# Two gate evaluations moved one step earlier on ScalarE, with the next weight split right behind each

### Which function is being tuned?

```python
def second_block(x, mem, norm_g, w_in, ...):
    h = rms_norm(x, norm_g[l])
    proj = jnp.einsum('bsd,de->bse', h, w_in[l])
    u_a, g_a, q_b, k_b, v_b, f_b, g_b, q_m, g_m = split_cols(proj)
    y_a = pool_mixer(u_a, w_pool[l], pool_scale[l])
    ...
    y_b = from_heads(fox_attention(q, k, v, logf))      # 8 heads, causal, 4 blocks of 128 queries
    ...
    y_m = from_heads(memory_attention(q_mh, k_m, v_m))  # 4 heads, 256 memory tokens
    mixed = jnp.concatenate([y_a * jax.nn.silu(g_a),
                             y_b * jax.nn.silu(g_b),
                             y_m * jax.nn.silu(g_m)], axis=-1)
    x = x + jnp.einsum('bse,ed->bsd', mixed, w_out[l])
```

### What does the change do?

`gate` now ends with the split that used to follow it. For j = 0 and 1 the order of ScalarE's instructions stays as it was. `gate(2)` moves from step 14 to step 13 and `gate(3)` from step 17 to step 16, and their splits (chunks `N_OUT` and `N_OUT + 1`), which stood in steps 15 and 18, come with them. No work is added or removed.

```diff
@@ -1429,6 +1429,7 @@
                 act.activation(SG[:, (2, 3, 0, 1)[j]], bk(6), ACT.Silu)
                 act.activation(second, bk(7), ACT.Copy if j < 2 else ACT.Silu).then_inc(sg_made, 1)
                 act.preload_act_table_set("natural_log_exp_and_others")
+                split_next(E_CHUNK[j])
 
             def forget_rows_of(j):
 
@@ -1490,15 +1491,10 @@
                     act.dma_start(WP[:, :, :], w_pool).then_inc(pool_w_loaded, 16)
                 if u in (5, 9):
                     gate((u - 5) // 4, PU[:, (u - 5) // 4])
-                    split_next(E_CHUNK[(u - 5) // 4])
-                if u == 14:
+                if u == 13:
                     gate(2, SG[:, 4])
-                if u == 15:
-                    split_next(E_CHUNK[2])
-                if u == 17:
+                if u == 16:
                     gate(3, SG[:, 5])
-                if u == 18:
-                    split_next(E_CHUNK[3])
             for j in range(4):
                 split_next(N_OUT + j)
             for m in range(KB):
```

### What does the profiler show before the change?

How to read it: one execution, slowest core, us unless ns; L and a number is a source line. 1 busy time by engine, 2 the same in 40 slices (tenths; PEclk the granted TensorE clock), 3 DMA queues, 4 the chain that set the end, 5 groups by cost and what they waited for, 6 DMA issues and landing times.

```text
span 1566.8 us, 21697 instructions
## 1 busy us (share of the span) xinstructions
PE 1510.8 (96%) x8236; PEld 1265.1 (81%) x8236; DVE 877.0 (56%) x1282; ACT 618.0 (39%) x774; POOL 544.5 (35%) x408
## 2 busy tenths in 40 slices
PE   7999999999999999999997999999999999999999
PEld 5888888798888888889775898888888897777667
DVE  7778687466665651026686376665640175465741
ACT  3555455244222332235555253222322255554540
POOL 3000002244554545451311515555545444522222
PEclk9999999999999999999999999999999999999999
DMA  7511221232222222232210213222232312322111
GB/s 224 133 55 55 63 73 54 81 135 81 86 102 99 89 107 82 105 108 81 85 52 27 81 55 108 84 104 93 95 108 80 108 67 83 133 81 71 68 54 54
DMA packets 22293, 137.21 MB, mean 88 GB/s; under 512 B 2456, under 2 KB 4808, under 8 KB 6992
## 3 DMA queue, kind: packets, MB, share of 16 engines
q1 hardware_dynamic: 16992, 124.79, 22.9%
q10 hardware_dynamic: 5232, 11.45, 2.9%
HBM read 132.02 MB, written 4.21 MB: 87 GB/s over the span
## 4 chain that ended last, share of the span: by engine, by line
PE 58%; issue 29%; POOL 6%; DVE 3%; ACT 1%; DVEq 1%; DMA 0%; ACTq 0%; POOLq 0%; SPq 0%
PE pair L415 18%; PE pair L416 18%; PE pair L417 18%; POOL WL L371 4%; POOL WL L380 3%; PE pair L978 1%; PE pair L965 1%; ACT WH L1085 1%; PE pair L897 1%; PE pair L955 1%; DMA RAW<-stream 0%; DVE H L1705 0%; DVE SY L1710 0%; DVEq L1738 0%; DVE PL L2043 0%
## 5 line engine op out<-in xcount | busy, mean ns | idle before, releaser
L371 POOL TENSOR_TENSOR WL<-RAW,WH 128x512 fp32r<-128x512 f32 x268 | 367.3, 1403 | 461.7 <-ACT WH L1085 461.7
L415 PE MATMUL pair<-AH,WH 128*128 128x512 f32 (+1 forms) x1240 | 472.9, 381 | 15.8 <-POOL WL L371 11.6
L417 PE MATMUL pair<-AH,WL 128*128 128x512 f32 (+1 forms) x1240 | 462.9, 373 | 0.0
L416 PE MATMUL pair<-AL,WH 128*128 128x512 f32 (+1 forms) x1240 | 462.8, 373 | 0.0
L1085 ACT ACTIVATE WH<-RAW 128x2048 fp32r<-128x2048 f32 x115 | 219.8, 1913 | 503.0 <-PE pair L417 477.1
L380 POOL TENSOR_TENSOR WL<-RAW,WH 128x512 fp32r<-128x512 f32 x136 | 177.1, 1334 | 541.5 <-ACT WH L1085 541.5
L415 PEld LDWEIGHTS pair<-AH,WH 128*128 128x128 f32 x1240 | 233.6, 188 | 62.0 <-POOL WL L371 11.6
L417 PEld LDWEIGHTS pair<-AH,WL 128*128 128x128 f32 x1240 | 233.4, 188 | 41.8
L416 PEld LDWEIGHTS pair<-AL,WH 128*128 128x128 f32 x1240 | 233.7, 188 | 40.8 <-issue 1.9
L415 PE MATMUL pair<-GH,WH 128*128 (+2 forms) x416 | 150.3, 361 | 0.8 <-POOL WL L380 0.8
L1850 DVE TENSOR_SCALAR CA<-pair,PAR 128x512 f32<-128x512 f32 x88 | 67.3, 806 | 148.1 <-PE pair L417 144.8
(11 more groups left out here) (234 smaller groups left out, 2036.1 us busy)
## 6 DMA issues: line engine op xcount, KB each, us to landing
RAW<-stream SPq DMA_DIRECT2D x115, 1024.0 KB, 4.9
H<-x_t SPq DMA_DIRECT2D x2, 1024.0 KB, 7.0
bias_rows<-ROWS ACTq DMA_DIRECT2D x1, 2048.0 KB, 24.6
H<-x_t SPq DMA_DIRECT2D x1, 2048.0 KB, 7.4
BIAS<-bias_rows ACTq DMA_DIRECT2D x1, 2048.0 KB, 7.9
FBC<-forget_rows ACTq DMA_DIRECT2D x4, 512.0 KB, 3.8
out<-H ACTq DMA_DIRECT2D x8, 256.0 KB, 2.0
CON<-consts ACTq DMA_DIRECT2D x1, 513.5 KB, 4.6
```

The costliest lines, as they stand in the source:

```text
L371: pool.tensor_tensor(WL[w][:, part], RAW[raw][:, part], WH[w][:, part].bitcast(F32), ALU.subtract).then_inc(w_lo, 1)
L415: pe.matmul(out_, wh, xh, start=start, stop=False, skip_group_check=shared)
L416: pe.matmul(out_, wh, xl, start=False, stop=False, skip_group_check=shared)
L417: return pe.matmul(out_, wl, xh, start=False, stop=stop, skip_group_check=shared)
```

### What were the times without the change?

| | |
|---|---|
| median of 3 executions | 1569.03 us (1568.55 to 1569.8) |
| profiled execution, its own time | 1568.55 us |
| its span | 1566.8 us |
| TensorE matmul busy | 1510.8 us (96%) |
| VectorE busy | 877.0 us (56%) |
| ScalarE busy | 618.0 us (39%) |
| GpSimd busy | 544.5 us (35%) |
| mean granted TensorE clock | 0.995 |
| chain that ended last | PE 58%, issue 29%, POOL 6%, DVE 3%, ACT 1% |

### Faster or slower?

The edit cost 0.6% of the run time.

| | before | after |
|---|---|---|
| median | 1569.36 us (5 executions, 1568.55 to 1570.24) | 1579.33 us (5 executions, 1577.26 to 1579.58) |
| profiled execution, its own time | 1568.55 us | 1578.94 us |
| its span | 1566.8 us | 1577.1 us |
| mean granted TensorE clock | 0.995 | 0.990 |

The ratio after to before is 1.006, with a 95% interval of 1.0046 to 1.0074: slower by 10 us.

A forecast was written before the change was run, and what follows sets the result against it. The prediction took TensorE to bound this stage. Its terms, 3.1 us at gate 2, 1.5 at gate 3 and 2.4 for the clock, summed to 7.0 us, giving 1576.0 us, range 1572.8 to 1578.2.

The forecast's parts named there:

- Nothing is gained by having the output chunks' splits earlier: Splits of the two output chunks: nothing in the trace waits for them, so having them earlier brings nothing.
- The exponential stands behind gate and split: ScalarE at gates 2 and 3: projection wait, two SiLUs, table load and split precede an exponential; 5.9 us pass at gate 1.
- 3.1 us at gate 2 and 1.5 us at gate 3: Transposes of unit 15 start at 1490.3 instead of 1487.13, those of unit 18 near 1510.8 instead of 1509.31; both delays stay.
- 2.4 us for a fall of the clock at gate 2: After a pause grown from 0.33 to about 3.5 us, six to nine matmuls at 0.43 instead of 0.23 us and slower transposes.
- TensorE does not regain the delay: Rival: TensorE regains the delays in its next steps, time about 1569.0 us; little expected, as TensorE is dense between these points.

### Why the prediction had the direction right, but the two waits too short

**The main cause.** The changed kernel is 10 us slower (1569.36 to 1579.33 us), and 8.34 us of it are two longer waits of TensorE for attention weights. The transposes of unit 15 start 14.38 us after the projection in front of them began, instead of 9.48, and those of unit 18 after 14.26 instead of 10.82 us. TensorE does the projection first and then pauses for 5.24 instead of 0.33 us and for 6.51 instead of 3.06 us. The softmax exponential that the transposes need now runs on ScalarE behind a wait for the whole projection, two SiLUs (1.1 us), a table load (1.28 us) and a weight split (1.91 us), where it used to run during the projection. And the split sets off GpSimd's subtraction just when VectorE scales the exponential's outcome, which stretches the scaling from 0.88 to 2.38 us and from 0.75 to 2.46 us. Both repeated to 0.01 us in a second profile of each kernel. Variants with one part changed at a time give the shares. At gate 2 the early gate alone made the wait 1.47 us longer, the split behind it, with GpSimd's subtraction held back, 1.94 us more, and the subtraction beside the scaling another 1.49 us. At gate 3 these were 0.0, 1.7 and 1.7 us.

**Nothing is gained by having the output chunks' splits earlier: right.** With the splits early and the gates in their old steps the kernel took 1568.62 us against 1569.48, a ratio of 0.9994 (0.9985 to 1.0003).

**The exponential stands behind gate and split: right.** The prediction took 5.9 us from the first SiLU to the end of a 512-key exponential from gate 1, which had this order already; at gate 2 it then took 5.91 us. The gates alone, without the splits in front of the exponentials, gave 1571.98 us, and a wait only 1.47 us longer at gate 2 and no longer one at gate 3, where VectorE's maximum of the next unit hides it. Most of the cost needs both moves at once: gates and splits together cost 10 us, the gates alone 2.5 and the splits alone nothing.

**3.1 us at gate 2 and 1.5 us at gate 3: the step that failed.** The two waits grew by 4.90 and 3.44 us. The prediction let VectorE scale and hand over in 0.95 us, a duration from before the change, when GpSimd was idle until 1492.90. After the change the scaling runs beside the subtraction. With ScalarE's order as changed, but GpSimd held back until these scalings were done, they took 0.88 and 0.75 us again, the two waits shrank by 1.49 and 1.71 us, and the kernel took 1576.72 us. That is 3.2 of the 3.7 us by which the two terms were too small; the other 0.5 us are mostly the 0.27 us from the end of the exponential to the start of the scaling (1491.21 to 1491.48, with the reciprocal in it), which 0.95 and 0.9 us left out at both places. The trace of before showed the stretching too: at gate 1, from which the 5.9 us were read, the scaling behind the exponential reads

```profile
1455.25 2.44 DVE L2043 TENSOR_SCALAR PL<-PL,SMALL 128x512 f32<-128x512 f32 x2
```

beside GpSimd's subtraction from 1453.45. The prediction copied one engine's rows from the right place and the next engine's from another. In that step it cost little, because TensorE had a projection to do and paused for only 0.57 us before the transposes.

The Trainium skill (SBUF — State Buffer, Who interferes with whom) says that `tensor_scalar` in a two-port mode and a GpSimd instruction take the same pair of SBUF ports, and that the one issued first holds it for its whole instruction. The changed kernel's timeline agrees. The two halves of the scaling of unit 15, and the two subtractions that run at that time, each taken singly:

```profile
1491.48 0.97 DVE L2039 TENSOR_SCALAR PL<-PL,SMALL 128x512 f32<-128x512 f32 x1
...
1492.38 1.48 DVE L2039 TENSOR_SCALAR PL<-PL,SMALL 128x512 f32<-128x512 f32 x1
...
1490.90 1.27 POOL L380 TENSOR_TENSOR WL<-RAW,WH 128x512 fp32r<-128x512 f32 x1
...
1492.13 1.45 POOL L380 TENSOR_TENSOR WL<-RAW,WH 128x512 fp32r<-128x512 f32 x1
```

Each half of the scaling ends about 0.28 us after a subtraction does (1492.45 after 1492.17, 1493.86 after 1493.58).

**2.4 us for a fall of the clock at gate 2: the fall came; gate 3 was left out.** Behind the 5.24 us pause the eight transposes took 1.97 us instead of 1.09, and the mean granted clock from 1484 to 1499 us was 0.77 and 0.66 in two profiles, against 1.00 and 1.00 before; the slow matmuls were at the lower of the two levels, 1.2 GHz. From these transposes to the second half of the next projection TensorE took 12.72 and 14.09 us, 1.4 and 2.7 more than before: the forecast of 2.4 lies between them. The forecast made it up of six to nine projection matmuls at 0.43 us; one profile had about five slow ones and the other none, only slow transposes and products with the values. The prediction also held the slow stretch at gate 3 fixed, which it is not: it cost 2.8 and 0.0 us in two profiles before and 1.5 and 2.2 us after. Both places together lost 2.8 and 4.9 us to slow matmuls after the change and 2.8 and 0.0 us before: 2.5 us more in the mean of two profiles each, and anything from 0.1 to 4.9 by pairs. The Trainium skill (TensorE: Matmul & The Clock Gate, Part 1: The HAM clock gate) says that the gate follows how busy TensorE has been; the clock's fall after the longer pauses agrees, and no run here shows exactly when it falls.

**The time.** 1569.4 + 8.3 for the two waits = 1577.7 us; the other 1.6 us up to the median of 1579.33 fit the clock's part, which two profiles of each kernel don't size any better. In the four variants the median less 1569.48 us and less the longer waits was 1.0 us (gates alone), -0.9 (splits alone), -0.3 (gate 2 with its split alone) and 2.1 us (GpSimd held back), so a remainder of this size is not tied to a cause. In the first pair of profiles 1.9 us arose ahead of the changed code; since that lead varied between 1475.9 and 1479.5 us over eight profiles of six kernels with the same instructions there, and was 1477.65 us in a profile of either kernel, it is not laid to the change.

**TensorE does not regain the delay: right.** Between the two places, from the transposes of unit 15 to the second half of the next projection, TensorE took 11.35 us or more in all eight profiles (11.36 before, 12.72 after), and from the second piece of the output projection to the end all eight took 47.47 to 47.56 us.

### What carries over to other kernels?

An instruction moved up on an engine with a fixed order delays all that then stands behind it: ask what its new successor is, and whether the busiest engine waits for that at this point and has other work meanwhile. When a duration is taken from another place in the trace that already has the new order, follow that place through every engine to the end of the wait, not through the first engine only. Work that the moved instruction releases elsewhere (here GpSimd's subtraction) changes its time too, and may stretch a neighbour's instructions.

### What did the runs show of the hardware?

- A VectorE scaling of 128x512 float32 in SBUF, two instructions in 0.88 us alone, took 2.38 us beside GpSimd subtractions of 1.27 to 1.45 us each, 2.44 us at another place, and once 2.95 us. A pair of 128x128 scalings took 0.48 us, and 1.53 us where a subtraction ran beside it (with the splits alone early).
- Pauses of TensorE of the same length, 3.06 us at the same instruction of the same kernel, were followed by 1.2 GHz matmuls in one profile (2.75 us lost) and by none in another. A pause of 1.82 us, with the gates alone moved, was followed by matmuls at the lower level. The length of one pause did not decide it. At gate 2 a fall followed in all five profiles with a pause of 1.82 to 5.25 us in front of the transposes, and in none of three with 0.33 us.
